# An encoder layer: 23 normed tiles and HGRN's decayed k turned by DMA, weight loads moved, and a reordered end

### What does this kernel compute?

```python
x += 0.5 * swiglu(rms_norm(x, n1), w1g, w1u, w1d)              # FFN 1, D_FF = 2816, D_MODEL = 1024
z = rms_norm(x, n_mix) @ w_in                                  # conv value/gate, q, f, i, gate
# conv group (512 ch): GLU, depthwise conv (31), LayerNorm, swish
# HGRN group (4 heads of 128), chunks of 64 rows:
f = lb + (1 - lb) * sigmoid(z_f); g_cum = cumsum(log f)
q_dec = silu(q) * exp(g_cum);  k_dec = (1 - f) * exp(-g_cum)
o = tril(q_dec @ k_dec.T) @ v + q_dec @ S
S = exp(g_last) * (S + k_dec.T @ v)                            # needs k with its rows on partitions
x += concat(conv, rms_norm(o) * silu(gate)) @ w_out
x += softmax(rms_norm(x) @ wq @ K.T / 16) @ V @ wo             # 4 heads, 256 memory tokens
x += 0.5 * swiglu(rms_norm(x, n2), w2g, w2u, w2d)              # FFN 2
y = rms_norm(x, n_final)
```

### What was edited?

Twenty-three of the normed tiles are turned by a transposing DMA issued by SyncE in place of TensorE's eight transposes and ScalarE's copy: both memory tiles, tiles 8 to 10 and 12 to 16 ahead of attention, and tiles 0 to 3 and 8 to 16 ahead of FFN 2. The k tiles of HGRN are turned by one DMA each, straight into `kdT`; for this `kd` is laid out tile by tile. The loads of wq and wo are issued in HGRN slots 2 and 6 in place of before slot -1, and the two loads of `hist` earlier. In FFN 2 the last item's first two hidden blocks come before the down projection of the item before, and its last two behind it; squares and final scales are placed to match. A down projection waits for one hidden block at a time.

```diff
-        kd = [qk0[:, 2048:4096].rearrange("p (h n) -> p h n", h=4), at(54272, "kd1", [128, 4, 512], BF16)]
+        kd = [qk0[:, 2048:4096].rearrange("p (q h n) -> p q h n", q=4, h=4), at(54272, "kd1", [128, 4, 4, 128], BF16)]
...
+        NDMA = {NBMEM, NBMEM + 1}
+        NDMA |= {NBATT + t for t in (8, 9, 10, 12, 13, 14, 15, 16)} | {NBF2 + t for t in (0, 1, 2, 3)}
+        NDMA |= {NBF2 + t for t in range(8, NT)}
...
+        def xnb_free(w, n):
+            if n >= 2:
+                if n - 2 in NDMA:
+                    w.wait_ge(l_nt[n % 2], by_dma(n - 1, n % 2))
+                else:
+                    w.wait_ge(s_xT, by_pe(n - 1))
...
+            def norm_turn(n, dst, rows=128):
+                w.wait_ge(s_xn, n + 1)
+                e.dma_start_transpose(out=dst, in_=xnb[n % 2][0:rows, :]).then_inc(l_nt[n % 2], 16)
...
+            for mt in range(2):
+                norm_turn(NBMEM + mt, mnT[:, :, mt * 128:(mt + 1) * 128])
...
+            def k_turn(t):
+                w.wait_ge(s_kd, heads_done(t // 4))
+                if t >= 2:
+                    w.wait_ge(s_P, 2 * t - 2)
+                e.dma_start_transpose(out=kdT[t % 2][:, :].rearrange("p (h k) -> p h k", h=4),
+                                      in_=kd[(t // 4) % 2][:, t % 4, :, :].rearrange("p h n -> p (h n)")).then_inc(l_kT[t % 2], 16)
+
+            w.wait_ge(s_yT, 17)
+            k_turn(0)
+            k_turn(1)
...
+            k_turn(2)
             for u in range(1, 17):
+                if u <= 14:
+                    k_turn(u + 2)
...
+            w.wait_ge(s_grp, made("aq", 7))
+            for t in (8, 9, 10):
+                norm_turn(NBATT + t, xgA[0][:, :, (t - 8) * 128:(t - 7) * 128])
+            w.wait_ge(s_grp, made("aq", 15))
+            for t in range(12, 16):
+                norm_turn(NBATT + t, xgA[1][:, :, (t - 12) * 128:(t - 11) * 128])
+            norm_turn(NBATT + 16, xgAS[:], 64)
             gain(NBF2, n_ffn2)
+            w.wait_ge(s_sc, 24)
+            for t in range(4):
+                f_turn(1, t)
+            w.wait_ge(s_sc, 34)
+            w.wait_ge(s_grp, made("wo", 33))
+            for t in range(8, NT):
+                f_turn(1, t)
...
             w.wait_ge(s_cvu, 20)
-            e.dma_start(out=wq[:], in_=wq_d.rearrange("(k p) f -> p k f", p=128)).then_inc(l_wq, 16)
-            e.dma_start(out=wo[:], in_=wo_d.rearrange("(k p) f -> p k f", p=128)).then_inc(l_wo, 16)
...
+                if u == 2:
+                    e.dma_start(out=wq[:], in_=wq_d.rearrange("(k p) f -> p k f", p=128)).then_inc(l_wq, 16)
+                if u == 6:
+                    e.dma_start(out=wo[:], in_=wo_d.rearrange("(k p) f -> p k f", p=128)).then_inc(l_wo, 16)
...
             def norm_T(n, rows=128):
+                if n in NDMA:
+                    return
...
+                    if p == 1 and i == NI - 2:
+                        gate_up(i + 1, (0, 1))
+                        down(i)
+                        gate_up(i + 1, (2, 3))
+                        continue
...
-            def k_T(t):
-                b, lo, rows = t // 4, (t % 4) * 128, rows_of(t)
-                w.wait_ge(s_kd, heads_done(b))
-                w.wait_ge(s_kTc, t)
-                w.wait_ge(s_cvo, 3)
-                for h in range(4):
-                    mm = e.transpose(out=B4b[0:rows, h * 128:(h + 1) * 128], in_=kd[b % 2][:, h, lo:lo + rows], identity=idb[:])
-                mm.then_inc(s_kT, 1)
...
             def h_state(t, c):
                 cl = 64 if t < 16 else 32
-                w.wait_ge(s_kTc, t + 1)
+                w.wait_ge(l_kT[t % 2], 16 * (t // 2 + 1))
...
-                    w.wait_ge(s_kT, t + 1)
-                    if t >= 2:
-                        w.wait_ge(s_P, 2 * t - 2)
-                    e.copy(out=kdT[t % 2][0:rows, :], in_=B4b[0:rows, 0:512]).then_inc(s_kTc, 1)
...
-                w.wait_ge(s_xT, n - 1)
+                xnb_free(w, n)
...
                 if b >= 2:
-                    w.wait_ge(s_kT, 4 * (b - 1))
+                    for par in range(2):
+                        w.wait_ge(l_kT[par], 32 * (b - 1))
```

More of the change, by code:

```diff
@@ L265, in build_nc @@
         t_cvo = sem("t_cvo"); t_x2 = sem("t_x2"); t_S = sem("t_S"); t_y = [sem(f"t_y{i}") for i in range(4)]
+        l_nt = [sem("l_nt0"), sem("l_nt1")]
         s_sq = sem("s_sq"); s_mh = sem("s_mh"); s_ms = sem("s_ms"); s_rs = sem("s_rs")
@@ L281, in build_nc @@
         s_eg = sem("s_eg"); s_egn = sem("s_egn"); s_egl = sem("s_egl"); s_qd = sem("s_qd"); s_kd = sem("s_kd")
-        s_kT = sem("s_kT"); s_kTc = sem("s_kTc"); s_AT = sem("s_AT"); s_ATm = sem("s_ATm"); s_P = sem("s_P")
+        l_kT = [sem("l_kT0"), sem("l_kT1")]; s_AT = sem("s_AT"); s_ATm = sem("s_ATm"); s_P = sem("s_P")
         s_U = sem("s_U"); s_S = sem("s_S"); s_Sb = sem("s_Sb"); s_o = sem("s_o"); s_osq = sem("s_osq"); s_rso = sem("s_rso")
@@ L339, in head_cols, with by_pe, by_dma, norms_done @@
             return 512 if i < 16 else 256
+        NDMA = {NBMEM, NBMEM + 1}
+        NDMA |= {NBATT + t for t in (8, 9, 10, 12, 13, 14, 15, 16)} | {NBF2 + t for t in (0, 1, 2, 3)}
+        NDMA |= {NBF2 + t for t in range(8, NT)}
+        def by_pe(n):
+            return n - len([m for m in NDMA if m < n])
+        def by_dma(n, par):
+            return 16 * len([m for m in NDMA if m < n and m % 2 == par])
+        def norms_done(w, n):
+            w.wait_ge(s_xTc, by_pe(n))
+            for par in range(2):
+                if by_dma(n, par) > 0:
+                    w.wait_ge(l_nt[par], by_dma(n, par))
+        def xnb_free(w, n):
[4 more added lines that the diff above has]
+                    w.wait_ge(s_xT, by_pe(n - 1))
         def sp(e):
@@ L366, in sp, with f_turn @@
             e.dma_start(out=xres[0:64, 16, :], in_=x_in[2048:2112, :]).then_inc(l_x[4], 16)
+            def norm_turn(n, dst, rows=128):
+                w.wait_ge(s_xn, n + 1)
+                e.dma_start_transpose(out=dst, in_=xnb[n % 2][0:rows, :]).then_inc(l_nt[n % 2], 16)
+            def f_turn(p, t):
+                b = [b for b in range(5) if t in FT[b]][0]
+                lo = (t - FT[b][0]) * 128
+                norm_turn((NBF1, NBF2)[p] + t, ffn_mem[p][0][b][:, :, lo:lo + rows_of(t)], rows_of(t))
             w.wait_ge(l_wd[1], 16)
@@ L398, in sp @@
                             in_=xres[:, FT[b][0]:FT[b][-1] + 1, :]).then_inc(t_x1[b], 16)
+            w.wait_ge(s_hz, 2)
+            for i in range(2):
+                e.dma_start(out=hist[i][2:32, :], in_=st_conv[i]).then_inc(l_sm, 16)
             w.wait_ge(s_xa, XA)
@@ L403, in sp @@
             e.dma_start(out=cbB[:], in_=cb_d.partition_broadcast(128)).then_inc(l_ch, 16)
-            w.wait_ge(s_hz, 2)
-            for i in range(2):
-                e.dma_start(out=hist[i][2:32, :], in_=st_conv[i]).then_inc(l_ch, 16)
             def xg_store(b):
-                w.wait_ge(s_xTc, NBMIX + 4 * b + 4)
+                norms_done(w, NBMIX + 4 * b + 4)
                 e.dma_start(out=xnd[b], in_=xgC[b % 2][:]).then_inc(t_xg[b % 2], 16)
@@ L732, in norm_T @@
             def norm_T(n, rows=128):
+                if n in NDMA:
+                    return
                 w.wait_ge(s_idb, 1)
                 w.wait_ge(s_xn, n + 1)
-                w.wait_ge(s_xTc, n)
+                w.wait_ge(s_xTc, by_pe(n))
                 for k in range(KC):
@@ L741, in kv_step @@
             def kv_step(s):
-                w.wait_ge(s_xTc, NBMIX)
+                norms_done(w, NBMIX)
                 w.wait_ge(s_kve, s)
@@ L759, in ffn, with gate_up @@
                 nb = (NBF1, NBF2)[p]
-                def gate_up(i):
+                def gate_up(i, only=(0, 1, 2, 3)):
                     gi, b = ITEMS[i]
@@ L768, in gate_up @@
                     if p == 1 or i >= 2:
-                        w.wait_ge(s_xTc, nb + FT[b][-1] + 1)
+                        norms_done(w, nb + FT[b][-1] + 1)
                     if p == 0 and i == 1:
@@ L777, in gate_up @@
                     for fi in range(2 if p == 0 and i < 2 else 0, gf):
+                        if fi not in only:
+                            continue
                         u = p * UA + U[i] + fi
@@ L813, in down @@
                     w.wait_ge(l_wd[s], 16 * (3 * p + gi // 2 + 1))
-                    w.wait_ge(s_h, p * UA + U[i + 1])
+                    if p == 0 or i < NI - 1:
+                        w.wait_ge(s_h, p * UA + U[i + 1])
                     for ti, t in enumerate(FT[b]):
@@ L827, in down @@
                             for fi in range(gf):
+                                w.wait_ge(s_h, p * UA + U[i] + fi + 1)
                                 mm = e.matmul(pd[d % 3][:, :], lhsT=hT[i % 2][:, fi, ti * 128:ti * 128 + 128],
@@ L835, in halves @@
                     c = 256 * h
-                    w.wait_ge(s_xTc, nb + 4 * i + 2 * h + 2)
+                    norms_done(w, nb + 4 * i + 2 * h + 2)
                     w.wait_ge(l_wga, 16)
@@ L900, in pairs @@
```

(64 more changed lines are left out.)

### What did one profiled run look like?

One profiled execution on the slowest core, in us unless ns is written; L12 is line 12 of the kernel. 1 busy time (PEld: TensorE's weight loads), 2 busy tenths in 40 slices (PEclk: granted clock), 3 DMA queues, 4 the chain that ended last, 5 costly groups with the idle time before them and its releaser, 6 DMA issues.

```text
span 1571.7 us, 26805 instructions; the slowest of 8 cores (1564.0 to 1571.7 us)
## 1 busy us (share of the span) xinstructions
PE 1493.9 (95%) x9396; PEld 787.3 (50%) x9396; DVE 817.3 (52%) x1310; ACT 546.5 (35%) x1079; POOL 189.9 (12%) x309
## 2 busy tenths in 40 slices
PE   7899999999999999988999999988999999999996
PEld 5454454544454556653445444554554545444543
DVE  1453443444456656665777656564543434444457
ACT  3532111111112343565777576565311110111133
POOL 2221000000000121221111121013100000000012
PEclk9999999999999999999999999999999999999998
DMA  9856025336141487236224350047031200450014
GB/s 184 192 103 98 14 42 83 59 73 108 28 68 77 142 170 195 79 81 156 108 94 164 133 147 1 15 55 108 1 68 28 27 14 7 75 81 1 1 57 165
DMA packets 83987, 129.74 MB, mean 83 GB/s; under 512 B 17787, under 2 KB 55547, under 8 KB 82833
## 3 DMA queue, kind: packets, MB, share of 16 engines
q0 software_dynamic: 47248, 52.58, 22.7%
q1 hardware_dynamic: 36609, 75.45, 14.3%
HBM read 143.84 MB, written 34.00 MB: 113 GB/s over the span
## 4 chain that ended last, share of the span: by engine, by line
PE 83%; DVE 5%; DMA 5%; issue 3%; ACT 3%; POOL 1%; SPq 0%; DVEq 0%; POOLq 0%; ACTq 0%
PE ps_ta L785 10%; PE ps_tb L785 9%; PE ps_td L799 9%; PE ps_tc L799 9%; PE ps_tg L828 6%; PE ps_tf L828 6%; PE ps_te L828 6%; PE ps_tT L737 2%; DMA sb_wg_f<-w1g 2%; PE ps_tb L1029 1%; DMA sb_xgH<-xnd 1%; PE ps_ta L1019 1%; PE ps_ta L1242 1%; PE ps_tc L1019 1%; PE ps_tb L1123 1%
## 5 line engine op out<-in xcount | busy, mean ns | idle before, releaser
L1400 ACT ACTIVATE sb_sg_f<-ps_ta 128x512 f32<-128x512 f32 (+2 forms) x110 | 57.4, 522 | 391.0 <-PE ps_ta L785 387.1
L1768 DVE TENSOR_TENSOR sb_hT_f<-sb_sg_f,ps_tc 128x512 bf16<-128x512 f32 (+2 forms) x110 | 65.3, 594 | 227.8 <-PE ps_tc L799 200.2
L1768 DVE TENSOR_TENSOR sb_hT_f<-sb_sg_f,ps_td 128x512 bf16<-128x512 f32 (+2 forms) x110 | 65.3, 593 | 216.9 <-PE ps_td L799 215.9
L785 PE MATMUL ps_ta<-sb_xnT_f,sb_wg_f 128*128 128x512 bf16 (+2 forms) x864 | 171.3, 341 | 2.9 <-DVE sb_xres L2120 1.5
L799 PE MATMUL ps_tc<-sb_xnT_f,sb_wu_f 128*128 128x512 bf16 (+2 forms) x864 | 171.3, 341 | 0.4 <-DVE sb_hT_f L1768 0.4
L785 PE MATMUL ps_tb<-sb_xnT_f,sb_wg_f 128*128 128x512 bf16 (+2 forms) x864 | 171.3, 341 | 0.0
L799 PE MATMUL ps_td<-sb_xnT_f,sb_wu_f 128*128 128x512 bf16 (+2 forms) x864 | 171.3, 341 | 0.0
L1400 ACT ACTIVATE sb_sg_f<-ps_tb 128x512 f32<-128x512 f32 (+2 forms) x110 | 57.3, 521 | 217.3 <-PE ps_tb L785 214.7
L828 PE MATMUL ps_tg<-sb_wd_f,sb_hT_f 128*128 128x512 bf16 x472 | 122.7, 379 | 1.9 <-DVE sb_xres L1809 1.8
L828 PE MATMUL ps_te<-sb_wd_f,sb_hT_f 128*128 128x512 bf16 x468 | 121.9, 379 | 0.9 <-DVE sb_xres L1809 0.5
L828 PE MATMUL ps_tf<-sb_wd_f,sb_hT_f 128*128 128x512 bf16 x468 | 121.8, 379 | 0.8 <-DVE sb_xres L1809 0.5
(11 more groups left out here) (319 smaller groups left out, 1995.3 us busy)
## 6 DMA issues: line engine op xcount, KB each, us to landing
sb_xres<-x1d SPq DMA_DIRECT2D x16, 512.0 KB, 3.4
y_out<-sb_yb SPq DMA_DIRECT2D x16, 512.0 KB, 3.0
x2d<-sb_xres SPq DMA_DIRECT2D x14, 512.0 KB, 2.6
x1d<-sb_xres SPq DMA_DIRECT2D x3, 2048.0 KB, 8.0
sb_xres<-x2d SPq DMA_DIRECT2D x3, 2048.0 KB, 9.7
sb_wd_f<-w1d POOLq DMA_DIRECT2D x5, 1024.0 KB, 11.1
sb_wd_f<-w2d POOLq DMA_DIRECT2D x5, 1024.0 KB, 8.2
sb_xres<-x_in SPq DMA_DIRECT2D x8, 512.0 KB, 12.6
```

The source lines that it names most:

```text
L785: mm = e.matmul(pg[u % 2][:, 0:n], lhsT=wgs[s][:, k, fi * 128:(fi + 1) * 128], rhs=xnT[b][:, k, :], start=(k == 0), stop=(k == KC - 1))
L1400: e.activation(out=sg[u % 2][:, 0:n], in_=pg[u % 2][:, 0:n], func=AF.Silu).then_inc(s_sg, 1)
L1768: e.tensor_tensor(out=hT[i % 2][:, fi, 0:n], in0=sg[u % 2][:, 0:n], in1=pu[u % 2][:, 0:n], op=ALU.mult).then_inc(s_h, 1)
```

### What were the times without the change?

| | |
|---|---|
| three timed runs | 1570.72, 1776.22, 1777.92 us |
| profiled execution, its own time | 1573.23 us |
| its span, slowest core | 1571.7 us (cores 1564.0 to 1571.7) |
| granted clock, all cores | 0.987 to 0.991 |
| PE busy | 1493.9 us, 95% |
| DVE busy | 817.3 us, 52% |
| ACT busy | 546.5 us, 35% |
| POOL busy | 189.9 us, 12% |
| hardware-queue DMA, share of 16 engines | 14.3% |
| software-queue DMA, share of 16 engines | 22.7% |

### Faster or slower?

Change in run time: -0.63%.

| | before | after |
|---|---|---|
| median of five timed runs | 1571.92 us | 1561.33 us |
| ratio, 95% interval | | 0.9937 [0.9917, 0.9956] |
| profiled execution, its own time | 1573.23 us | 1558.82 us |
| its span, slowest core | 1571.7 us | 1557.3 us |
| PE busy | 1493.9 us | 1480.7 us |

The kernel became 0.6% faster, 10.6 us by the medians and 9.9 us by the ratio: beyond noise, within 2%. Runs in which one die's cores showed a lower clock (they are why three runs before had a median of 1776 us) are left out of the ratio but not of the medians, so where the two differ the ratio decides.

What follows compares the result with a forecast made beforehand. The prediction took TensorE to set the pace. From 1573 us it subtracted 30 us gross gain and added 14 us of stalls from 40 transposing DMAs on SyncE's queue, giving 1557; it forecast 1556 us, range 1541 to 1584.

Steps and rivals of the forecast that it cites:

- the stalls forecast in attention and the second FFN: Waits for tile buffers: 4 us in attention (tiles 10 and 11), 5 us at the second FFN's start (nine tiles, two buffers).
- Norm tiles: Taking 23 norm tiles off TensorE gives 13.7 us, at 0.60 us each.
- k's transposes: In HGRN, taking all 68 transposes of k off TensorE gives about 7 us.
- The wait for xgH: Moving the loads of wq and wo later frees the one xgH load that TensorE waits 6.6 us for.
- The end: In the tail, two hidden blocks after the second-last down projection take norm scaling off the end: estimated 3 us.
- Price of a turn: A transposing DMA on SyncE takes about 9 us per 128x1024 tile, half that for a 128x512 tile of k.
- the 17.4 us of a pair of turns: Median landing time of the trace's only two transposing DMAs, issued together beside a weight load; basis of the 9 us.
- the caveat: The price of about 9 us per turn holds if the load beside the two traced turns did not stretch them.
- Waits for k: In HGRN, the first k tile, turned just before its use, stalls 5 us; no other stall for k is counted.
- most are hidden: Most k turns cost no wait: an HGRN slot takes about 12.5 us and two k tiles may be ahead.

### Why was the prediction right in its sum and wrong in its parts?

The forecast was 1556 us (its own sum gives 1557) against 1573 before; 1561.33 us was measured, inside the range of 1541 to 1584 us. The direction holds: work taken off TensorE came back where nothing new made it wait. The gain was 10.6 us by the medians (14.4 between the two profiled executions) in place of 17. That the sum came so near is partly luck: the stalls forecast in attention and the second FFN did not come (9 us too many), those of HGRN were 13 us larger than forecast, and the gains missed by 1.5 to 4 us each, both ways.

The main cause of the outcome: moving the loads of wq and wo (10.4 us in the kernel before, with that edit alone) and turning 23 norm tiles by DMA (12.2 us, by putting them back) gain, and turning k by DMA loses 13.4 us (with k back on TensorE the kernel took 1547.92 us). With 1.1 us from the reordered end this makes -10.3 us; -10.6 was measured. By the ratios the terms are 10.7, 11.3 and 14.0 us, -9.1 in all against -9.9; each is uncertain by 2 to 3 us. With k back on TensorE, and all else as changed, the kernel gained 24.0 us over the kernel before. The earlier loads of `hist` and the finer waits of the down projection were not tried alone; the sums leave about 1 us for them.

- **Norm tiles, forecast 13.7 us at 0.60 us each: 12.2 us.** The busy time of a group of eight transposes, 0.60 us, is seven steps of about 55 ns and one whole transpose of 219 ns, whose end overlaps what follows. A shorter stage is the better measure: over nine tiles the start of the second FFN shrank by 4.66 us, 0.52 us each.
- **k's transposes, forecast 7 us: 3.7 us.** Here the same error is larger. Four transposes were busy for 0.39 us, and without them a slot took 12.35 us in place of 12.57, 0.22 us less, or 55 ns each. The Trainium skill, TensorE: Matmul & The Clock Gate, section Back-to-back issue gap, gives N / 2.4 + 2.5 ns from start to start for isolated matmuls at full clock, about 56 ns for N = 128, and about 81 ns for N = 128 in a sustained stream of weight loads and matmuls. These transposes, each with a weight load, agree with the first figure and not with the second.
- **The wait for xgH, forecast 6.6 us: about 10 us.** The forecast took the wait of TensorE alone. Behind it the granted clock was at the 1.2 GHz level for part of the slot (0.84 over the slot), so the slot was 9.3 us longer than its neighbours (21.90 against 12.57).
- **The end, an estimate of 3 us: 1.1 us** (24.92 to 23.81 us).
- **Price of a turn, forecast 9 us for a norm tile: 3.1 us in the median** of 23. The first two ahead of the second FFN, issued close behind its first weight loads, took 10.0 us each and the third 7.0; TensorE waited for none of the 23. The forecast divided the 17.4 us of a pair of turns that was issued beside a weight load; the caveat was stated and then not followed. The 9 us of waits put down for attention and the second FFN therefore did not come.
- **Waits for k, forecast 5 us for the first tile and nothing more: 18.0 us of longer slots.** This step failed: "most are hidden" was judged by the mean length of a slot and a turn's mean price. Tile 0 cost 6.5 us, near the forecast: its turn was issued 1.4 us after TensorE had run out of work. But the first turn of a block can only be issued once the block's last head of k is written, one slot ahead of its use, and the change itself puts a 2 MB load beside those of tiles 4 and 8. They took 11.5 and 12.1 us in place of about 4, TensorE stood 2.9 and 3.5 us, and with the lower clock behind it the slots grew by 4.5 and 5.1 us. Tile 12's slot grew by 1.9 us without any wait for its turn. With the loads two slots later both waits were gone, and the load of wq hit the last load of xgH instead, at no gain (1562.68 us). With the loads in slots 7 and 9 the kernel took 1557.06 us (ratio 0.9904 against 0.9937, which is not clear of noise), with a wait at tile 12 where the load of wo reached its turn. No placement of the loads came near the 1547.92 us of k on TensorE.

In these collisions turns, x2d stores and `xgH` loads on the hardware queue lengthen together while a 2 MB load runs on the software queue: turns from about 4 to 11 or 12 us, x2d stores from about 3 to between 9 and 13 us. The Trainium skill, DMA: Bandwidth & Descriptors, section Queues, rings and completion order, says that each DMA engine takes turns between the queues it has work for, packet by packet. The runs fit that, but do not show it by themselves, and which share the packets' sizes have in it was not tried. A slow store also acts at one remove: SyncE waits for it, and what stands behind it in program order is issued late, which with the load of wq in slot 3 cost waits of 4 to 5 us on six of eight cores.

Tile 12's slot had 0.64 and 0.93 us of short idle times near each other, where the kernel before had 0.20 and 0.93. Behind them matmuls ran slower on six of the eight cores and not on the other two, with the same idle times. Why stays open.

### What carries over to other kernels?

Work that moves from a full engine to a DMA gains less than its busy time says, down to the start-to-start time of its instructions (0.22 us of 0.39 for four transposes), and it pays the landing time of the slowest copy, not the mean: look for the instance with the least slack (here the first tile of each block) and for the large load that runs beside it. When one change both moves a load and adds short transfers, place the two against each other, and against every transfer that shares the in-order issuing queue. A stall of TensorE can cost more than its own length: those of 2.9 and 3.5 us made their slots 4.5 and 5.1 us longer, since the clock was lower behind them.

### What did the runs show of the hardware?

- A transposing DMA of a 128x1024 bf16 tile within SBUF lands 3.1 us after issue in the median and holds SyncE for 1.2 us; one of 128x512 took 4.0 us in the median of 17 and 2.4 at the least. Issued some 4 us behind a 2 MB load on the software queue it took 11.5 and 12.1 us.
- TensorE stood 2.9 and 3.5 us for tiles 4 and 8, and the granted clock over each slot was 0.90: part at 1.2 GHz, directly behind the wait. On two other cores the waits at tile 8 were 2.3 and 2.6 us, and the eight matmuls behind them took 1.90 us, no longer than usual. Without waits over 1.7 us the HGRN slots ran at a mean of 0.99.
- A 2 MB load with conversion from f32 to bf16 took 17 to 21 us in slots 2 and 6, and up to 25.6 us in slot 9 beside other loads.
